# Taps two tiles behind, tile copies of all partitions, and layer norm products of two token groups side by side

**Trace summary.** The page is one execution under the profiler, slowest core; times in us unless marked ns, Lnnn a source line. Parts: engine busy times, 40 slices in busy tenths (PEclk is TensorE's granted clock), DMA queues, the critical chain, the costliest instruction groups (busy, mean ns, idle before and its releaser), DMA issues.

```text
span 2620.6 us, 45583 instructions; the slowest of 8 cores (2608.9 to 2620.6 us)
## 1 busy us (share of the span) xinstructions
PE 2510.2 (96%) x17096; PEld 1274.5 (49%) x17096; DVE 1126.4 (43%) x1796; ACT 647.0 (25%) x1244; POOL 246.1 (9%) x261
## 2 busy tenths in 40 slices
PE   5899999999989999999899999999999999999998
PEld 2445555555544445555444444544444444444443
DVE  5544173746431112233254422463726354463726
ACT  4553253434620001222275001401010100001013
POOL 1000133333220000000000000000000000000000
PEclk9999999999999999999999999999999999999999
DMA  9297489898874469999645565463344343543333
GB/s 229 38 200 133 67 193 203 195 201 207 180 171 85 71 77 164 195 187 181 138 65 129 97 137 84 87 104 65 65 78 80 69 65 66 85 76 65 65 65 137
DMA packets 233755, 314.35 MB, mean 120 GB/s; under 512 B 10917, under 2 KB 185253, under 8 KB 228869
## 3 DMA queue, kind: packets, MB, share of 16 engines
q0 software_dynamic: 161952, 163.91, 42.2%
q1 hardware_dynamic: 71590, 147.53, 19.0%
HBM read 399.29 MB, written 48.76 MB: 171 GB/s over the span
## 4 chain that ended last, share of the span: by engine, by line
PE 85%; DMA 4%; SPq 3%; ACT 3%; DVE 3%; issue 2%; DVEq 0%; ACTq 0%; POOL 0%; POOLq 0%
PE bank L896 66%; SPq L2657 3%; PE bank L1106 3%; PE tbank L1106 2%; PE tbank L1094 2%; PE bank L1094 2%; PE bank L1073 2%; PE tbank L1073 2%; PE bank L1360 1%; DMA U<-ub 1%; DMA m_x<-x_main 1%; PE bankOS L896 1%; PE bank L1280 1%; DMA p_x<-x_pre 1%; DMA S0z<-sg_in 0%
## 5 line engine op out<-in xcount | busy, mean ns | idle before, releaser
L896 PE MATMUL bank<-hfT,wslot 128*128 128x512 bf16 (+1 forms) x3072 | 473.8, 317 | 0.0
L896 PE MATMUL bank<-hT,wslot 128*128 128x512 bf16 (+1 forms) x2368 | 433.5, 345 | 1.1 <-ACT cv L1735 0.8
L896 PE MATMUL bank<-wslot,fT 128*128 128x512 bf16 x1920 | 422.0, 379 | 0.0
L2409 DVE TENSOR_TENSOR x<-bank,x 128x512 f32<-128x512 f32 x480 | 330.6, 691 | 92.3 <-DVE x L2409 62.8
L896 PEld LDWEIGHTS bank<-hfT,wslot 128*128 128x128 bf16 x3072 | 230.7, 98 | 243.7 <-issue 2.9
L896 PEld LDWEIGHTS bank<-hT,wslot 128*128 128x128 bf16 x2368 | 200.4, 98 | 227.8 <-issue 6.1
L896 PEld LDWEIGHTS bank<-wslot,fT 128*128 128x128 bf16 x1920 | 186.6, 98 | 226.2 <-issue 3.3
L1839 ACT ACTIVATE xs<-bank 128x512 f32<-128x512 f32 (+1 forms) x192 | 84.2, 471 | 797.5 <-PE bank L896 796.3
L2397 DVE SCALAR_TENSOR_TENSOR fT<-bank,xs 128x512 bf16<-128x512 f32 (+1 forms) x192 | 97.1, 533 | 373.2 <-ACT xs L1839 373.1
L2520 POOL DMA_DIRECT2D wslot<-w_in x74 | 71.6, 970 | 774.2 <-PE bank L896 308.3
L896 PE MATMUL bank<-oT,wslot 128*128 128x512 bf16 (+1 forms) x768 | 121.2, 320 | 2.5 <-DVE oT L2141 2.5
(11 more groups left out here) (290 smaller groups left out, 2763.6 us busy)
## 6 DMA issues: line engine op xcount, KB each, us to landing
wslot<-w_ff POOLq DMA_DIRECT2D x31, 2048.0 KB, 14.6
wslot<-w_in POOLq DMA_DIRECT2D x14, 2048.0 KB, 21.6
U<-ub SPq DMA_DIRECT2D x256, 100.0 KB, 5.0
wslot<-w_in POOLq DMA_DIRECT2D x44, 512.0 KB, 11.6
wslot<-w_in POOLq DMA_DIRECT2D x18, 1024.0 KB, 19.7
S0p<-sg_in SPq DMA_DIRECT2D x32, 512.0 KB, 6.0
sg_s<-S0p SPq DMA_DIRECT2D x32, 512.0 KB, 6.4
S0q<-sg_in SPq DMA_DIRECT2D x24, 512.0 KB, 7.3
```

Source lines behind the costliest of these rows:

```text
L896: ins = e.matmul(out, lhsT=l, rhs=r, start=(i == 0), stop=(i == n - 1))
L2409: e.tensor_tensor(out=x1[tb][:, cg * 512:(cg + 1) * 512], in0=pbank[B.of[key]], in1=x1[tb][:, cg * 512:(cg + 1) * 512], op=ALU.add).then_i ...
```

**Timings so far.**

| | before |
|---|---|
| time, median of 3 | 2625.33 us (2624.41 to 2625.98) |
| profiled execution | 2622.17 us |
| its span, slowest core (core 3) | 2620.6 us |
| spans of the eight cores | 2608.9 to 2620.6 us |
| TensorE busy | 2510.2 us, 96% |
| VectorE, ScalarE, GpSimd busy | 43%, 25%, 9% |
| granted TensorE clock, core 3 | 0.990 |

**Task.**

```python
h = rmsnorm(x, g_norm1)
z = h @ w_in                      # q, k, v, g, a_lr, glu_a, glu_b, gate_a, gate_b
...
u = glu_a * jax.nn.sigmoid(glu_b)
u_ext = jnp.concatenate([s_conv.astype(u.dtype), u], axis=1)
c = lax.conv_general_dilated(u_ext, w_dw[:, None, :], window_strides=(1,), padding='VALID',
                             feature_group_count=CONV_CHANNELS) + b_dw    # 31 taps, 2048 channels
c = layernorm(c, g_ln, b_ln)      # over the 2048 channels
y_b = jax.nn.silu(c) @ w_pw2
s_conv_new = u_ext[:, -(CONV_WIDTH - 1):]
mixed = jax.nn.sigmoid(gate_a) * y_a + jax.nn.sigmoid(gate_b) * y_b
x = x + mixed @ w_out
...                               # then rmsnorm and a squared-ReLU MLP
```

**Modification.** The taps of tile cc-2 now run inside tile cc, after its first two products of 512 tokens, and those of tiles 14 and 15 among the gate products. The product of `glu_b` comes ahead of that of `glu_a`. The channels of a tile are permuted on the host (weights, states and outputs alike), so that `ub` is copied by 8 transfers that each read all 128 partitions and write 16, in place of 16 transfers that each read 16 partitions and write 64. The diagonal blocks are built at the end of a tile's work on VectorE. The statistics of token group 1 follow at once on those of group 0, in banks of their own; group 2 reuses bank 4 when the mean of group 0 is read. The order of the gate products around them is new, with five banks in turn up to the last taps. The copy of the old convolution state (`sc_s`) from memory to memory moves from the convolution stage into the MLP.

```diff
--- before.py
+++ after.py
@@ -112,15 +112,17 @@
 
 GATING = [("gb", q, c, t) for q in range(4) for c in range(4) for t in range(3)]
 LAG = 3
-MIX = [("sum", 13), GATING[0], GATING[1], ("sum", 14), GATING[2], GATING[3], ("taps",), GATING[4], GATING[5], GATING[6],
-       GATING[7], GATING[8], ("sum", 15), GATING[9], GATING[10], GATING[11], ("stat", 0), ("stat", 2), GATING[12],
-       ("stat", 1), ("fin", 0), ("fin", 2), ("fin", 1)]
-_n = 13
+MIX = [GATING[0], ("taps", 14), GATING[1], ("sum", 13), *GATING[2:8], ("taps", 15), ("sum", 14), *GATING[8:11], ("sum", 15),
+       *GATING[11:15], ("stat", 0), ("stat", 1), GATING[15], ("fin", 0), ("fin", 1), GATING[16], ("stat", 2), GATING[17],
+       ("fin", 2), GATING[18]]
+_n = 19
 for _t in range(3):
     for _b in range(4):
-        MIX += GATING[_n:_n + 3]
-        _n += 3
+        _m = 2 if (_t, _b) in ((0, 3), (1, 1), (1, 3), (2, 1), (2, 2), (2, 3)) else 3
+        MIX += GATING[_n:_n + _m]
+        _n += _m
         MIX += [("ap", _t, 4 * _b + _i) for _i in range(4)]
+MIX += GATING[_n:]
 OUT_TB = (4, 5, 6, 7, 0, 1, 2, 3)
 F_SEQ = (4, 8, 5, 6, 7, 0, 1, 2, 3)
 F1_FIRST = ([(j, t) for t in (1, 0, 2) for j in range(4)] + [(j, t) for j in range(4, 8) for t in (1, 0, 2)])
@@ -270,8 +272,8 @@
     tbank = [nc.alloc_psum_tensor("tbank%d" % i, [128, 1024], BF16)[:] for i in range(2)]
     pbank = bank + [bankOS] + tbank
     fbank = {4: bank[4], 5: bankOS, 6: tbank[0].bitcast(F32), 7: tbank[1].bitcast(F32)}
-    mean_bank = (fbank[4], fbank[7], fbank[6][:, 0:64])
-    msq_bank = (fbank[5], fbank[6], fbank[6][:, 64:128])
+    mean_bank = (fbank[4], fbank[7], fbank[4][:, 0:64])
+    msq_bank = (fbank[5], fbank[6], fbank[4][:, 64:128])
     ones_f = cst[:, K_ONESM:K_ONESM + 128]
     OS, T0 = 5, 6
     tbank1 = bank[1].bitcast(BF16)
@@ -680,22 +682,25 @@
 
     for cc in range(16):
         for g in range(2):
+            ring(("gb_", cc, g), rda)
             ring(("ga_", cc, g), rdd)
-            ring(("gb_", cc, g), rda)
+            if g == 0 and cc >= 2:
+                for k in range(3):
+                    ring(("conv", cc - 2, k), rda)
+        ring(("sb_", cc), rda)
         ring(("sa_", cc), rdd)
-        ring(("sb_", cc), rda)
         if cc >= LAG:
             plan_sum(cc - LAG)
-        if cc:
-            for g in range(3):
-                ring(("conv", cc - 1, g), rda)
-    stat_before = B.now.get(4)
+    mix_banks = 5
     for u in MIX:
         if u[0] == "gb":
-            ring(u, rda, 4)
+            ring(u, rda, mix_banks)
         elif u[0] == "taps":
             for g in range(3):
-                ring(("conv", 15, g), rda, 4)
+                ring(("conv", u[1], g), rda, mix_banks)
+            if u[1] == 15:
+                mix_banks = 4
+                stat_before = B.now.get(4)
         elif u[0] == "sum":
             plan_sum(u[1])
         elif u[0] == "stat":
@@ -712,7 +717,7 @@
             t1_ok.plan(u)
             t2_ok.plan(u)
             cb_ok.plan(u)
-    B.now[4] = (ln_m, 0)
+    B.now[4] = (ln_v, 2)
     for q in range(4):
         for c in range(4):
             for t in range(3):
@@ -862,7 +867,7 @@
     for cc in range(16):
         dg_ok.plan(cc)
         sct_rd.plan(cc)
-        for _ in range(16):
+        for _ in range(8):
             ld_u4[cc % 2].plan(cc)
         for _ in range(4):
             ld_cb[cc % 2].plan(cc)
@@ -915,7 +920,7 @@
         if key == ("ga", 0):
             return ("ga0", 3, 2)
         if kind == "glu":
-            return ("sb_", 2 * i + 1)
+            return ("sa_", 2 * i + 1)
         if kind in ("ga", "wo", "gb", "pw"):
             return (kind, i, 3, 2)
         if kind == "f1":
@@ -1257,9 +1262,8 @@
             if stat_before is not None:
                 out, last = stat_before
                 e.wait_ge(*out.at(last))
-        if t == 1:
-            e.wait_ge(*ln_m.at(2))
-            e.wait_ge(*ln_v.at(2))
+        if t == 2:
+            e.wait_ge(*ln_m.at(0))
         for name, dst, acc in (("mean", mean_bank[t], acc_m), ("msq", msq_bank[t], acc_q)):
             e.matmul(dst[:, 0:n].rearrange("p (f t) -> p f t", f=2), lhsT=ones_f, rhs=acc[:, :, half],
                      start=True, stop=True).then_inc(mm.sem, 1)
@@ -1292,11 +1296,13 @@
             if cc % 2 == 0:
                 e.wait_ge(*ld_w[slot_of[key]].at(key))
             for g in range(2):
-                for key, c0 in ((("ga_", cc, g), 0), (("gb_", cc, g), 256)):
+                for key, c0 in ((("gb_", cc, g), 256), (("ga_", cc, g), 0)):
                     free(e, key)
                     group(e, key, pbank[B.of[key]],
                           [(ws[:, kc, c0:c0 + 128], hT[:, kc, g * 512:(g + 1) * 512]) for kc in range(16)])
-            for key, c0 in ((("sa_", cc), 0), (("sb_", cc), 256)):
+                if g == 0 and cc >= 2:
+                    pe_taps(e, cc - 2)
+            for key, c0 in ((("sb_", cc), 256), (("sa_", cc), 0)):
                 free(e, key)
                 bk = pbank[B.of[key]]
                 for kc in range(16):
@@ -1304,8 +1310,6 @@
                 for kc in range(16):
                     ins = e.matmul(bk[:, 32:96], lhsT=ws[:, kc, c0:c0 + 128], rhs=hT[:, kc, 1024:1088], start=(kc == 0), stop=(kc == 15))
                 ins.then_inc(mm.sem, 1)
-            if cc:
-                pe_taps(e, cc - 1)
 
     def pe_mix(e):
         for u in MIX:
@@ -1319,7 +1323,7 @@
                 group(e, u, pbank[B.of[u]][:, 0:n],
                       [(ws[:, kc, c * 128:(c + 1) * 128], hT[:, kc, c0:c0 + n]) for kc in range(16)])
             elif u[0] == "taps":
-                pe_taps(e, 15)
+                pe_taps(e, u[1])
             elif u[0] == "stat":
                 pe_stat(e, u[1])
         for q in range(4):
@@ -1751,6 +1755,8 @@
                 if cc:
                     e.wait_ge(*u_ok.at((cc - 1, "main")))
                 e.activation(out=sg[g], in_=pbank[B.of[key]], func=AF.Sigmoid).then_inc(rda.sem, 1)
+                if g == 0 and cc >= 2:
+                    act_taps(e, cc - 2)
             key = ("sb_", cc)
             e.wait_ge(*mm.at(key))
             if cc:
@@ -1758,18 +1764,18 @@
             e.activation(out=sgS, in_=pbank[B.of[key]][:, 0:96], func=AF.Sigmoid).then_inc(rda.sem, 1)
             if cc >= LAG:
                 act_square(e, cc - LAG)
-            if cc:
-                act_taps(e, cc - 1)
 
     def act_mix(e):
         for u in MIX:
             if u[0] == "gb":
                 _, q, c, t = u
                 c0, n = TG[t]
+                if u == GATING[0]:
+                    e.wait_ge(*mm.at(("conv", 14, 2)))
                 e.wait_ge(*mm.at(u))
                 e.activation(out=sgb[:, q * 4 + c, c0:c0 + n], in_=pbank[B.of[u]][:, 0:n], func=AF.Sigmoid).then_inc(rda.sem, 1)
             elif u[0] == "taps":
-                act_taps(e, 15)
+                act_taps(e, u[1])
             elif u[0] == "sum":
                 act_square(e, u[1])
             elif u[0] == "fin":
@@ -2260,12 +2266,6 @@
         for i in range(2):
             e.memset(ub[i][:, :, 800:804], 0.0).then_inc(ub_z.sem, 1)
         for cc in range(16):
-            in0 = bass.AP(id16.tensor, id16.offset, [list(id16.ap[0]), [0, 32], [1, 16], [0, 2]])
-            wv = wdwT[:, cc]
-            in1 = bass.AP(wv.tensor, wv.offset, [list(wv.ap[0]), [2, 32], [0, 16], [1, 2]])
-            if cc >= 2:
-                e.wait_ge(*mm.at(("conv", cc - 2, 2)))
-            e.tensor_tensor(out=dg[cc % 2].rearrange("p a (b c) -> p a b c", c=2), in0=in0, in1=in1, op=ALU.mult).then_inc(dg_ok.sem, 1)
             e.wait_ge(*ld_sct[cc % 2].at(cc))
             if cc >= 2:
                 e.wait_ge(*ld_u4[cc % 2].at(cc - 2))
@@ -2293,6 +2293,12 @@
             for f in range(2):
                 ins = e.tensor_copy(out=ue[:, f, :, 15:17], in_=unew[:, cc, 32:96].rearrange("p (s t f) -> p f s t", t=2, f=2)[:, f])
             ins.then_inc(u_ok.sem, 1)
+            in0 = bass.AP(id16.tensor, id16.offset, [list(id16.ap[0]), [0, 32], [1, 16], [0, 2]])
+            wv = wdwT[:, cc]
+            in1 = bass.AP(wv.tensor, wv.offset, [list(wv.ap[0]), [2, 32], [0, 16], [1, 2]])
+            if cc >= 2:
+                e.wait_ge(*mm.at(("conv", cc - 2, 2)))
+            e.tensor_tensor(out=dg[cc % 2].rearrange("p a (b c) -> p a b c", c=2), in0=in0, in1=in1, op=ALU.mult).then_inc(dg_ok.sem, 1)
             if cc >= LAG:
                 dve_sum(e, cc - LAG)
 
@@ -2650,19 +2656,16 @@
             e.wait_ge(*u_ok.at((cc, "ue")))
             if cc >= 2:
                 e.wait_ge(*mm.at(("conv", cc - 2, 2)))
-            for j in range(8):
-                for f in range(2):
-                    s = ub[cc % 2][16 * j:16 * j + 16, f, :]
-                    shifted = bass.AP(s.tensor, s.offset, [list(s.ap[0]), [1, 4], [1, 800]])
-                    e.dma_start(out=U[cc % 2][64 * f:64 * f + 64, j, :], in_=shifted).then_inc(ld_u4[cc % 2].sem, 16)
+            for f in range(2):
```

(23 more changed lines are left out.)

**Forecast.** TensorE was taken to bound the kernel, so its removed idle time goes straight into the end: 2625.3 - 23.8 (waits and issue) - 3 (slow products) + 2.5 (normalizing) = 2601 us, range 2594 to 2611.

**Outcome.** The edit cost 0.88% of the run time.

The changed kernel takes 2650.27 us (median of 7 runs), the kernel before in the same rounds 2625.98 us: the ratio is 1.0088, with an interval of 1.0074 to 1.0102. It is 0.9% slower, by about 23 us. (Runs in which one half of the chip ran at a clearly lower clock than the other are left out of the ratios and of the ranges of times here, for all kernels, and where a profile had such a half, only the cores of the other half are read.)

What follows compares the result with a forecast made beforehand.

Steps and rivals of the forecast that it cites:

- 17 us against the 25 us: Convolution stage: eight issues at up to 1.2 us plus 7.6 us landing take 17 us; the new order gives 25.
- The rival named in the prediction: Tile copies writing 16 partitions land slower, crowd out weights; taps wait 2 us more per tile, 2640 us; slower: chance 0.04.
- The taps' 13.9 us of waits for copies: Convolution stage: taps' waits for copies of the GLU tile, 13.9 us, go because copies get more time.
- The 3.4 us of gaps in issue: End of the taps' stage: TensorE's 3.4 us in issue goes as well.
- The 3 us of slow products behind the waits: Taps' stage: products run slower after a wait; an estimated 3 us saved, for two or three such places.
- The 6.5 us that the layer norm products waited for their banks: Layer norm products: separate bank pairs for token groups 0 and 1 remove the 6.5 us wait.
- The 2.5 us added for the normalizing work: Gate products: normalizing on ScalarE and VectorE starts later with fewer products to hide behind, an estimated 2.5 us added.

**Why the prediction was wrong.**

Forecast were 2601 us (2594 to 2611), by adding up the idle time of TensorE that the new order removes. Measured were 2650.3 us.

- **The main cause of the outcome** is the form of the new tile copies: each transfer writes 16 neighbouring partitions. With the copies alone put back, or with the same eight transfers writing every eighth partition instead, the kernel ran at 0.9915 and 0.9929 of the time before; with the neighbouring writes it runs at 1.0088. With these copies the hardware queue takes 148 ns a packet instead of 90, and everything that shares the DMA engines lands later: the weights after 25.2 us at the median (18.2 before) and 47.5 us at worst seen, while the slot in use lasts 35.6 us. TensorE waits 31.5 us for weights, and its products right behind those waits are slower, 9.97, 9.11 and 8.74 us in place of 7.07, 6.6 us more together.
- **The step that failed** is the cost of the new copies to everything else in the DMA queues: the sum had no term for it. The prediction priced a copy by its issue and its landing alone, 17 us against the 25 us that the new order gives the taps. It took the landing from the old copies' worst (7.6 us), as if only the size had changed; it was 11.0 us at the median, up to 17.7. Even so that deadline was kept: eight issues of 0.609 us and such a landing are 16 to 23 us, and the taps waited for nothing (0.3 us on one of the eight cores). The DMA share in the stage was already 0.94 before, so a dearer copy had to be paid by something, and it was the weight loads: the term put at nothing measured 31.5 us of waits and 6.6 us of slower products.
- **The rival named in the prediction** had the mechanism (16 partitions written, weights crowded out) and a time of 2640 us, but 0.04 as its chance. Its own terms, 2 us more of waiting on each of 16 tiles, would give 32 us on top of 2625, or 2657 us, so the 2640 does not come out of them. It placed the wait at the taps as well; that is what happens when the new copies are put alone into the kernel before (44.3 us of waits for the copies, 1.1 for weights). Rows of the trace before could not price the new form, and that itself should have given it more weight than 0.04.
- **The taps' 13.9 us of waits for copies coming back: right. The 3.4 us of gaps in issue, time in which TensorE waits for nothing that the profile shows: not in this kernel,** where they grew to 6.7 us. With the copies as before and the new order both went, and TensorE was busy for 280.00 of 280 us of the stage at full clock. No run shows what the gaps are.
- **The 3 us of slow products behind the waits: too small.** In the kernel before, two groups of taps took 3.32 and 3.61 us in place of 1.95, a group of 64 products 15.57 in place of 13.97, and the layer norm products behind their wait 3.9 in place of 2.1, which is 6.4 us.
- **The 6.5 us that the layer norm products waited for their banks: right by itself**; the two groups' products now run back to back.
- **The 2.5 us added for the normalizing work: mis-sized.** The waits for ScalarE went from 2.4 to 13.4 us, so that term was 11.0. Net of the 6.5 us saved, the stage of the gate products lost 4.5 us instead of winning 4. ScalarE does the normalizing in twelve blocks, between the sigmoids of the gates. A block of a large token group takes 7.3 us with two gates in it and 7.8 with three, so a gate moved ahead of the blocks hardly shortens ScalarE's work, while it takes TensorE's products away from beside it. With six gates fewer beside the blocks (29 in place of 35) TensorE waited at the end: 7.5 us before the first product with `w_pw2`.

The parts add up roughly: + 31.5 (weights) + 6.6 (slower products) + 4.5 (stage of the gate products) - 13.9 (taps' waits) + 3.3 (issue, 3.4 to 6.7) is 32.0 us. The 6.4 us of slow products of the kernel before and a wait of 0.8 us there for ScalarE are gone too, which leaves 24.8 us, against 26.1 between the slowest cores over the two stages.

With the copies working, the order of the work gains about what was forecast: with the spread writes four of five runs took 2607.1 to 2609.9 us, inside the range, and with the copies as before seven runs took 2605.4 to 2611.7 us. The forecast with 11.0 us in place of the 2.5 would have been 2609.5. So two steps missed: the copies' cost to the weights, which turned the outcome round, and the size of the normalizing term, which the order of the work can bear and still be faster.

**What to carry to other kernels.**

When a transfer between parts of the on-chip memory is reshaped, count the partitions that each side touches, and where they lie: fewer, larger transfers that each write 16 neighbouring partitions cost more here than as many that write every eighth partition, and more than twice as many of half the size that each write 64. Where the DMA share is near 1, price a changed transfer by what it does to the others in the queues (the weights' time to landing), not only by its own deadline. And when an order is rearranged to remove one wait, check which engine's work the moved products covered: here the gate products also gave TensorE something to do while ScalarE was normalizing.

**What the hardware showed that was not expected.**

- The narrow side matters when it is written. Before, every copy read 16 neighbouring partitions and wrote 64, at 90 ns a packet; after, every copy read 128 and wrote 16 neighbours, at 148 ns. Reading from few partitions, at this rate, showed no such price; no run varied the reading side alone.
- The DMA share went up while the bytes went down: 0.94 at 180 GB/s before, 1.13 at 154 GB/s after. The share alone does not tell whether the engines move much or the packets take long; time per packet (90 ns before, 148 after) does.
- The waits for weights were longer on the even cores (26.6 to 31.5 us) than on the odd ones (21.0 to 24.7 us). No run here explains it.
